# First pair of experts found by a product with one-hot tables, its weights loaded earlier, and the last gathers summed on DVE

## The chip, the cores and the metric

The kernel runs on one core of one Trainium2 chip. The metric is the device time of one execution, from launch to end, in microseconds (us). Names of engines: PE (matmul), DVE (vector), ACT (scalar), POOL (GpSimd), SP (issues the weight transfers).

## What is computed

One layer of an encoder over 512 tokens of width 1024, all in f32:

```python
h1  = LN1(alpha*h + mix(h))             # attention and Mamba-2 branches
moe = sum over 2 chosen experts of 32:  w * (silu(h1 @ w_gate[e]) * (h1 @ w_up[e])) @ w_down[e]
ple = sigmoid(h1 @ w_ple_gate + b) * (p @ w_ple)
out = LN2(alpha*h1 + moe + ple)
```

Each token goes to one group (argmax) and to its two best experts there. An expert has `w_gate` and `w_up` (1024 x 256) and `w_down` (256 x 1024), 1 MB each: 96 MB for 32 experts.

## The kernel before

**The stages.** Projections and the two branches take the span to about 404 us. Then come the output projection ("mix", L1081), LN1, the transposes of h1, the router (L1096), and the expert loop. The change touches what lies behind 404 us.

**The expert loop** takes the 32 experts in 16 pairs, 64 row places for each expert, so 128 rows a pair. For pair p:
- POOL gathers the pair's rows of h1 from DRAM into `xg` by an indirect DMA (`rows_fetched`, L781); row numbers come from `info`.
- PE transposes them (`rows_turned_in`, L1145), ACT copies them to `xgT`.
- PE: `gate_up` (L1180, 32 instructions), then ACT's tanh and DVE's two products (`hidden`, L2040, L2043), PE's `act_t` (L1205), ACT's copy, PE's `down` (L1195).
- ACT and DVE copy the result to `eout` (L2071 is DVE's half), POOL stores the rows to `y_rows` in DRAM (L801).

PE's own order in a pair is gate_up(p), transposes of the rows of pair p+1, half a tile of embedding work, act_t(p), down(p). Rows that belong to no token are skipped in gather and store.

**The weights** lie in a ring of 12 slots of 1 MB: two pairs. SP issues them in order of pairs. The gate and up weights of pair p (4 MB) wait for gate_up(p-2), its down weights (2 MB) for down(p-2). For pairs 0 and 1 the slots are freed by the mix stage: SP waits for the end of the mix products (`s_pe_mix`, L648) ahead of all twelve.

**Which rows.** From the router's logits DVE makes the two choices of each token; PE multiplies them with triangular tables for each choice's rank in its expert (L1158 to L1160, bank "rk"); DVE turns the ranks into row numbers `rowsU` (L1973 to L2009), with a jump for experts that have more than 64 tokens. Then DVE works out what such overflow needs (`ctl`, L2013, 16 steps). POOL scatters token number and weight to `row_info` in DRAM (L769, 8 indirect DMAs), reads it back as `info` (L774), and only then gathers pair 0.

**The embedding term** (`ple`) has 16 tiles. A tile is `ple_gate` (L1125, 16 instructions, two halves) and `ple_in` (L1131), then DVE's `ple_sum` (L1949), ACT's tanh (L1468) and DVE's `ple_out` (L1956, L1961). Ten tiles stand ahead of the loop (`EARLY = 10`), six in it, half a tile a pair from pair 2.

**The end.** Pairs 0 to 14 leave their rows in `y_rows`. Pair 15 is combined by PE products with `last_rows` (L1218). POOL gathers each token's two rows from `y_rows` with `compute_op=ALU.add` straight onto `base` (L811, 8 DMAs, the second four each behind the first of its tile); DVE adds the products of pair 15 (L2064); LN2 follows.

Of the kernel before, what the change touches and what calls it, by code (L numbers as in the profile page):

```python
# [17 lines left out]
ALU = mybir.AluOpType  # L18
# [7 lines left out]
P = 128  # L26
# [87 lines left out]
EARLY = 10  # L114
LATE_FROM = 2
NO_TOKEN = 4 * ROWS

# [6 lines left out]
def psum_plan(sems):  # L124
# [89 lines left out]
    for n in range(EARLY):  # L214
        if n == EARLY - 1:
            for b in range(2):
                unit(("xf", b), 1, ("xgT_sb", b + 1))
        unit(("pl", n), 1, ("pp_read", n + 1))
        if n == RANKS_AFTER:
            unit("rk", 1, ("rk_read", 1))  # L220
# [15 lines left out]
    last = {}  # L236
    for b in range(8):
        for s, v in holder[b]:
            last[s.name] = (s, max(v, last.get(s.name, (s, 0))[1]))
    return place, list(last.values())  # L240


def block_kernel(nc, aps, out):
    with ExitStack() as ctx:
# [104 lines left out]
        xg = [shaped(R_A + 3072 + D * b, "p (k n) -> p k n", k=KD, n=P) for b in range(2)]  # L349
        xgT = [shaped(r, "p (k t) -> p k t", k=KD, t=P) for r in (R_X, R_A)]  # L350
        eactT = shaped(R_A + 1024, "p (b k t) -> p b k t", b=2, k=2, t=P)
        eout = shaped(R_Y, "p (b n) -> p b n", b=2, n=D)
# [42 lines left out]
        for c in range(2):  # L395
            rv[8 + c] = token_info[:, :, c, 0].bitcast(F32)
        storeU = ctx.enter_context(nc.sbuf_tensor("storeU", [P, PAIRS], U32))
        rowsU = ctx.enter_context(nc.sbuf_tensor("rowsU", [P, 2 * NT], U32))
        ctl = ctx.enter_context(nc.sbuf_tensor("ctl", [P, EXTRA + 2], I32))
# [16 lines left out]
        s_base_ready = sem("base_ready")  # L416
        s_bple_in = sem("bple_in")
# [19 lines left out]
        s_h1_ready = sem("h1_ready")  # L437
        s_h1_st = sem("h1_st")
# [62 lines left out]
        s_rk_read = sem("rk_read")  # L501
# [39 lines left out]
            s_rk_read, s_rt_read, s_sc_read, s_seg_read, s_st_read, s_xt_read, s_yT_read, s_ya_read,  # L541
# [6 lines left out]
        xg_in = [sem(f"xg_in{b}") for b in range(2)]  # L548
        plan, plan_last = psum_plan(sems)
# [38 lines left out]

        block = ctx.enter_context(nc.Block())
# [3 lines left out]
        def _(sp):  # L593
# [25 lines left out]
            def gate_up_weights(p):  # L619

                for half in range(2):
                    for w, t in ((0, wg), (1, wu)):
                        slot = expert_slot(p % 2, half, w)
                        if p < 2:
                            name, value = MOE_FREED[slot]
                            sp.wait_ge(sems[name], value)
                        elif half == w == 0:
                            sp.wait_ge(s_gu_mm, p - 1)
                        src = t[p * 2 + half].rearrange("(p k) f -> p k f", p=P)
                        sp.dma_start(ring[:, slot], src).then_inc(slot_in[slot], 16)  # L630

            def down_weights(p):

                for half in range(2):
                    slot = expert_slot(p % 2, half, 2)
                    if p < 2:
                        name, value = MOE_FREED[slot]
                        sp.wait_ge(sems[name], value)
                    elif half == 0:
                        sp.wait_ge(s_y_mm, p - 1)  # L640
                    src = wd[p * 2 + half].rearrange("(p k) n -> p k n", p=P)
                    sp.dma_start(ringN[:, slot], src).then_inc(slot_in[slot], 16)
# [9 lines left out]
            for i in range(NT):  # L652
                sp.wait_ge(s_h1_ready, i + 1)
                sp.dma_start(h1_dram[i * P:(i + 1) * P], h1_words[:, i, :]).then_inc(s_h1_st, 16)
            gate_up_weights(1)
# [1491 lines left out]
```

## Time and profile before

| | us |
|---|---|
| median of 3 runs (lowest, highest) | 821.24 (820.75, 822.28) |
| profiled execution, its own time | 820.64 |
| its span, first to last instruction | 818.6 |
| PE busy | 739.7 (90%) |
| DVE / ACT / POOL busy | 403.5 / 191.0 / 162.2 |

The times below are from the profiled execution, counted from the start of its span; 2.04 us of its time lie outside the span. The chain of work that ended last is 63% PE, 23% DMA and 8% DVE. The mean granted TensorE clock is 0.976 of full speed.

### The profile page before, as it was taken

The page shows a single profiled execution, that of the slowest core. Times are in us where ns is not written, and L with a number is a line of the kernel's source. Part 1 is how long each engine was busy: PE and PEld are TensorE (multiplying, and loading weights), DVE is VectorE, ACT ScalarE, POOL GpSimd, SP SyncE. Part 2 cuts the span into 40 slices and gives each one's busy share as a digit, 9 for nine tenths or more (in the row PEclk, how much of TensorE's full clock was granted, in tenths as well). Part 3 has the DMA queues.
Part 4 walks back from the last instruction along what each step waited for, and adds up shares of the span by engine and source line. Part 5 has one row for each costly group of instructions (what it writes and reads, how often), then busy time and mean ns, then how long its engine had stood idle before and what let it go on. Part 6 is the DMA issues. An engine that isn't in the chain of part 4 may idle for free.

```text
span 818.6 us, 9489 instructions
## 1 busy us (share of the span) xinstructions
PE 739.7 (90%) x3703; PEld 499.5 (61%) x3703; DVE 403.5 (49%) x742; ACT 191.0 (23%) x335; POOL 162.2 (20%) x117
## 2 busy tenths in 40 slices
PE   5999999999999999999999999689987989798761
PEld 2898789998888887558644698434443434343220
DVE  6598956677678888372245676111211102101217
ACT  4212424555232322410000241021211112111121
POOL 4924680000222240000000004101101100111152
PEclk9999999999999999999999999899999999999986
DMA  9797223111112141423220499179999999999592
GB/s 310 278 385 174 62 93 104 52 52 53 52 52 70 40 97 52 180 102 125 82 77 0 171 403 300 32 304 422 419 419 422 418 421 419 419 414 421 226 199 110
DMA packets 61814, 172.55 MB, mean 211 GB/s; under 512 B 17125, under 2 KB 39855, under 8 KB 47946
## 3 DMA queue, kind: packets, MB, share of 16 engines
q1 hardware_dynamic: 52324, 141.79, 45.9%
q0 software_dynamic: 8752, 28.01, 10.7%
q10 hardware_dynamic: 694, 2.14, 0.7%
q8 instruction: 31, 0.51, 0.3%
q14 instruction: 13, 0.11, 0.0%
HBM read 155.52 MB, written 24.67 MB: 220 GB/s over the span
## 4 chain that ended last, share of the span: by engine, by line
PE 63%; DMA 23%; DVE 8%; issue 2%; POOL 1%; SPq 1%; ACT 1%; POOLq 0%; DVEq 0%
PE psum L853 30%; DMA ring<-in_w_exp_up_dram 15%; PE psum L1180 9%; PE psum L1081 7%; PE psum L1062 3%; DMA ring<-in_w_in_dram 3%; PE psum L1195 2%; DMA arena<-y_rows,rowsU 2%; PE psum L1011 2%; PE psum L1031 1%; PE psum L961 1%; PE psum L1125 1%; PE psum L930 1%; DMA row_info<-token_info,rowsU 1%; PE psum L948 1%
## 5 line engine op out<-in xcount | busy, mean ns | idle before, releaser
L853 PE MATMUL psum<-ring_r 128*128 128x512 f32 (+1 forms) x832 | 215.4, 346 | 3.2 <-DVE arena_r L1597 1.7
L853 PEld LDWEIGHTS psum<-ring_r 128*128 128x128 f32 x832 | 146.2, 193 | 24.3 <-issue 3.0
L853 PE MATMUL psum<-arena_r,ring_r 128*128 128x512 f32 (+1 forms) x416 | 141.4, 377 | 0.0
L1180 PE MATMUL psum<-ring,arena 128*64 128x512 f32 x512 | 116.7, 609 | 21.8 <-DMA ring<-in_w_exp_up_dram 19.8
L1291 ACT COPY arena<-psum 128x512 f32<-128x512 f32 (+4 forms) x104 | 58.3, 578 | 243.0 <-PE psum L1088 110.6
L730 POOL TENSOR_TENSOR ring_r<-ring,ring_r 128x2048 fp32r<-128x2048 f32 x16 | 73.8, 4620 | 204.4 <-ACT ring_r L1291 204.4
L1180 PEld LDWEIGHTS psum<-ring,arena 128*64 128x64 f32 x512 | 42.9, 140 | 94.3 <-issue 92.0
L853 PEld LDWEIGHTS psum<-arena_r,ring_r 128*128 128x128 f32 x416 | 79.7, 192 | 13.7 <-issue 0.5
L2040 DVE SCALAR_TENSOR_TENSOR arena<-arena,psum 128x256 f32<-128x256 f32 x16 | 9.8, 612 | 131.4 <-ACT arena L1479 131.4
L1195 PE MATMUL psum<-ring,arena 128*64 128x512 f32 x256 | 62.5, 633 | 6.1 <-issue 5.6
L1125 PE MATMUL psum<-arena 128*128 128x256 f32 x256 | 60.5, 387 | 0.0
L801 POOL DMA_INDIRECT y_rows<-arena,storeU x15 | 15.0, 999 | 214.8 <-DVE arena L2071 214.8
L1081 PE MATMUL psum<-ring,arena 128*128 128x512 f32 x128 | 55.2, 593 | 1.6 <-DVE arena L1879 1.6
L1125 PEld LDWEIGHTS psum<-arena 128*128 128x128 f32 x256 | 48.6, 195 | 6.3
L1291 ACT CAST ring_r<-ring 128x2048 fp32r<-128x2048 f32 x22 | 41.8, 1899 | 15.1 <-DMA ring<-in_w_in_dram 12.8
L2071 DVE COPY arena<-psum 128x512 f32<-128x512 f32 x16 | 11.1, 692 | 68.6 <-PE psum L1195 68.6
L1081 PEld LDWEIGHTS psum<-ring,arena 128*128 128x128 f32 x128 | 24.2, 190 | 32.1 <-issue 30.1
L1195 PEld LDWEIGHTS psum<-ring,arena 128*64 128x64 f32 x256 | 19.8, 145 | 39.2 <-issue 39.2
L853 PE MATMUL psum<-ring_r,arena_r 128*128 128x256 f32 (+1 forms) x144 | 41.4, 295 | 0.0
L1479 ACT ACTIVATE arena<-psum 128x256 f32<-128x256 f32 x16 | 6.1, 384 | 128.0 <-PE psum L1180 128.0
L1062 PE MATMUL psum<-arena,ring 128*128 128x512 f32 x64 | 27.6, 592 | 0.0
L853 PEld LDWEIGHTS psum<-ring_r,arena_r 128*128 128x128 f32 (+1 forms) x144 | 26.1, 181 | 2.1
(272 smaller groups left out, 883.9 us busy)
## 6 DMA issues: line engine op xcount, KB each, us to landing
ring<-in_w_exp_gate_dram SPq DMA_DIRECT2D x32, 1024.0 KB, 17.3
ring<-in_w_exp_up_dram SPq DMA_DIRECT2D x32, 1024.0 KB, 20.1
ring<-in_w_exp_down_dram SPq DMA_DIRECT2D x32, 1024.0 KB, 20.7
ring<-in_w_in_dram SPq DMA_DIRECT2D x18, 1024.0 KB, 5.2
y_rows<-arena POOLq DMA_DIRECT2D x12, 1024.0 KB, 17.0
ring<-in_w_out_ssd_dram SPq DMA_DIRECT2D x4, 1024.0 KB, 6.5
ring<-in_w_out_dram SPq DMA_DIRECT2D x4, 1024.0 KB, 5.1
arena<-in_w_ple_gate_dram SPq DMA_DIRECT2D x4, 1024.0 KB
```

The costliest lines, as they stand in the source:

```text
L730: g.tensor_tensor(lo, ring[:, SLOT_OF[seq]], hi.bitcast(F32), ALU.subtract).then_inc(s_w_lo, 1)
L801: g.indirect_dma_start(out=y_dram, out_offset=bass.IndirectOffsetOnAxis(ap=storeU[:, p:p + 1], axis=0), in_=eout[:, p % 2, :], in_offset=N ...
L853: t = mm(o, a, b, start=(first and j == 0), stop=(last and j == 2))
L1011: t = mm(o[:, m * P:(m + 1) * P], dta[:, c, hh:hh + 1].broadcast_to([P, P]), upper, start=True, stop=True)
L1062: t = mm(o, ringN[:, s, j % 2, n * P:(n + 1) * P], yaT[:, j, :], start=(j == 0), stop=(j == 3))
L1081: t = mm(o, mixT[:, k, i * P:(i + 1) * P], ringN[:, s, k % 2, b * 512:(b + 1) * 512], start=(k == 0), stop=(k == KD - 1))
L1125: mm(ple_bank(n)[:, 0:PS], h1T[:, i, k, :], pgw[s][:, k, :], start=(k == 0), stop=(k == KD - 1))
L1180: t = mm(psum[sides[half], parity, :], xgT[parity][:, k, sides[half]], ring[:, s:s + 2, k, :], start=(k == 0), stop=(k == KD - 1))
L1195: t = mm(psum[sides[half], 4 + b, :], eactT[:, parity, k, sides[half]], ringN[:, s, k, b * 512:(b + 1) * 512], start=(k == 0), stop=(k == 1))
L1291: return nc.scalar.copy(dst, src)
L2040: v.scalar_tensor_tensor(e, by_k(eth[:, u % 2, :]), 1.0, by_k(hg), ALU.add, ALU.mult).then_inc(s_eact_a, 1)
L2071: v.tensor_copy(eout[:, u % 2, 512:1024], psum[:, 5, :]).then_inc(signal, 1)
```

## The change

1. **Pair 0's rows.** Behind the rank product DVE works out row numbers without the jump (ranks of 64 and more are moved far away by `FAR`), then two tables `first_hot` of 128 x 512: row number equal to 0..127. PE multiplies them with `tokw` (weight and token number of each choice): 8 products with 2 columns into a bank "first". DVE copies them to `first_w` and `first_token`. POOL gathers pair 0 by `first_token`, ahead of the scatters to `row_info`. The final `rowsU` come behind that; both choices are worked out in one instruction (128 x 256).
2. **Order of loads.** SP issues eight of the twelve slots of pairs 0 and 1 before the mix products end (six behind `s_pe_ys`, two behind `s_ys_read`), and the other four behind `s_pe_mix`. The stores of h1 stand between.
3. **Embedding.** `EARLY` is 5; eleven tiles go into the loop by the table `LATE`: (n, half) after gate_up, after act_t and after down.
4. **One `xg`.** `xg` is now one buffer in place of two. `rows_fetched(p+2)` stands behind the store of pair p on POOL, and waits for the transposes of pair p+1. `eout` and other buffers move.
5. **The end.** POOL's eight last gathers go to ring slots 6, 7, 9, 10 without addition, behind `s_gu_mm` = 16; DVE adds them to `base` (`back_added`, 8 additions of 128 x 1024), the first four ahead of its copy of pair 15's result.

```diff
-EARLY = 10
-LATE_FROM = 2
+FIRST_AFTER = 2
+EARLY = 5
+FAR = 4 * ROWS
+LATE = {0: (((5, 1),), ((6, 0),), ((6, 1),)), 1: (((7, 0),), (), ((7, 1),))}
+LATE.update({p: (((6 + p, 0),), ((6 + p, 1),), ()) for p in range(2, 6)})
+LATE.update({p: (((12 + (p - 6) // 2, p % 2),), (), ()) for p in range(6, 14)})
...
             sp.wait_ge(s_pe_ya, KD)
             gate_slice(1)
+            weights_in(0, (2, 3, 4, 5))
+            weights_in(1, (0, 1))
             sp.wait_ge(s_ys_read, KD)
             gate_slice(0)
+            weights_in(1, (4, 5))
+            for i in range(NT - 1):
+                sp.wait_ge(s_h1_ready, i + 1)
+                sp.dma_start(h1_dram[i * P:(i + 1) * P], h1_words[:, i, :]).then_inc(s_h1_st, 16)
             sp.wait_ge(s_pe_mix, 2 * NT)
             sp.dma_start(wple, aps["w_ple"][0].rearrange("(k p) n -> p k n", p=P)).then_inc(s_wsmall_in, 16)
-            gate_up_weights(0)
-            down_weights(0)
+            weights_in(0, (0, 1))
...
+            def rows_fetched(p):
+                pool.wait_ge(s_xT_mm, 2 * p)
+                tokens = row_info[:, 2 * p + 1:2 * p + 2] if p else first_token[:, :]
+                g.indirect_dma_start(
+                    out=xg.rearrange("p k n -> p (k n)"), out_offset=None, in_=h1_dram,
+                    in_offset=bass.IndirectOffsetOnAxis(ap=tokens, axis=0),
+                    bounds_check=S - 1, oob_is_err=False).then_inc(s_xg_in, 16)
+            pool.wait_ge(s_h1_st, 16 * NT)
+            pool.wait_ge(s_first_read, 1)
+            rows_fetched(0)
+            pool.wait_ge(s_rows_ready, 1)
...
             for p in range(LAST):
-                if p + 2 <= LAST:
-                    rows_fetched(p + 2)
-                else:
+                if p == LAST - 1:
                     pool.wait_ge(s_pe_pl, 4 * NT)
...
                     out=y_dram, out_offset=bass.IndirectOffsetOnAxis(ap=storeU[:, p:p + 1], axis=0), in_=eout[:, p % 2, :],
                     in_offset=None, bounds_check=ROWS - 1, oob_is_err=False).then_inc(y_st[p % 2], 16)
+                if p + 2 <= LAST:
+                    rows_fetched(p + 2)
...
-            pool.wait_ge(s_base_ready, 4 * NT)
+            pool.wait_ge(s_gu_mm, PAIRS)
...
-                        out=base[:, i, :], out_offset=None, in_=y_dram,
+                        out=back(i, c), out_offset=None, in_=y_dram,
...
+                        bounds_check=ROWS - 1, oob_is_err=True).then_inc(y_gath[i], 16)
-                        bounds_check=ROWS - 1, oob_is_err=True, compute_op=ALU.add).then_inc(y_gath[i], 16)
...
+                if n == FIRST_AFTER:
+                    pe.wait_ge(s_onehot_ready, 2)
+                    o = opened("first", 2)
+                    for i in range(NT):
+                        for c in range(2):
+                            t = mm(o, first_hot[c][:, i, :], tokw[:, i, c, :], start=(i == c == 0), stop=(i == NT - 1 and c == 1))
...
+            link(v.tensor_scalar(t5, ranks, float(CAP), float(FAR), ALU.is_ge, ALU.mult))
+            rows_by_choice(rowf)
+            for c in range(2):
+                v.tensor_tensor(first_hot[c], iota_c.unsqueeze(1).broadcast_to([P, NT, P]),
+                                rowf[:, :, c:c + 1].broadcast_to([P, NT, P]), ALU.is_equal).then_inc(s_onehot_ready, 1)
+            ple_sum(1)
+            ple_out(0)
...
+            dve.wait_ge(s_pe_rk, 2)
+            link(v.tensor_copy(first_w, bank("first", 1)))
+            v.tensor_copy(first_token[:, :], bank("first", 2)[:, 1:2]).then_inc(s_first_read, 1)
...
+            for n in range(2, EARLY):
+                ple_sum(n)
+                ple_out(n - 1)
+            ple_out(EARLY - 1)
...
-            for n in range(EARLY):
-                if n == EARLY - 1:
-                    rows_copy(0, 0, True)
+            for n in range(EARLY - 1):
                 ple_tanh(n)
+            rows_copy(0, 0, True)
+            ple_tanh(EARLY - 1)
...
+            for i in range(NT):
+                back_added(i, 0)
             out_half((s_last_y, 1), 16 * (LAST // 2), LAST % 2, s_last_y)
             for i in range(NT):
-                dve.wait_ge(y_gath[i], 32)
+                back_added(i, 1)
                 added(i, (s_last_mm, i + 1), s_last_added)
```

POOL from the row information on, before. L774 reads `info` back, L781 gathers rows of h1, L801 stores a pair's result:

```order
L774 DMA info<-row_info 128x24x2 [waits w_row]
L781 DMA arena<-h_rows,info 128x1024 [waits w_row,h1_st,pe_pl]
L781 DMA arena<-h_rows,info 128x1024
L781 DMA arena<-h_rows,info 128x1024 [waits xT_mm,store_ready]
L801 DMA y_rows<-arena,storeU 3072x1024 [waits y_dve,y_act]
L781 DMA arena<-h_rows,info 128x1024 [waits xT_mm]
```

The same place in the changed kernel (L789 gathers, L805 reads back, L818 stores):

```order
L789 DMA arena<-h_rows,first_token 128x1024 [waits xT_mm,first_read,h1_st]
L800 DMA row_info<-token_info,rowsU 3072x2 [waits rows_ready]
L800 DMA row_info<-token_info,rowsU 3072x2 x7
L805 DMA info<-row_info 128x24x2 [waits w_row]
L789 DMA arena<-h_rows,info 128x1024 [waits xT_mm,w_row]
L818 DMA y_rows<-arena,storeU 3072x1024 [waits y_dve,y_act,store_ready]
L789 DMA arena<-h_rows,info 128x1024 [waits xT_mm]
```

Before, three gathers stand ahead of the first store, so the gather behind the store of pair p fetches pair p+3; now two do, and the one behind that store fetches pair p+2.

PE from the rows of pair 0 to the end of pair 0, before (L1145 transposes, L1125 and L1131 embedding, L1180 gate_up, L1205 act_t, L1195 down):

```order
L1145 MATMUL psum<-arena 128x128 [waits rk_read,xg_in0]
L1125 MATMUL psum<-arena 128x256 [waits pgw_in0,pp_read]
L1180 MATMUL psum<-ring,arena 64x512 [waits slot_in3,slot_in1,slot_in4,slot_in0,xgT_sb,pp_read]
L1145 MATMUL psum<-arena 128x128 [waits xgT_sb,xg_in1]
L1205 MATMUL psum<-arena 128x128 [waits eact_sb]
L1195 MATMUL psum<-ring,arena 64x512 [waits aT_sb,slot_in5,slot_in2]
L1180 MATMUL psum<-ring,arena 64x512 [waits slot_in10,slot_in9,xgT_sb,slot_in7,slot_in6]
```

The same stretch of the changed kernel (L1174 transposes, L1155 and L1158 embedding, L1216 gate_up, L1241 act_t, L1231 down):

```order
L1174 MATMUL psum<-arena 128x128 [waits h1T_read,xg_in]
L1155 MATMUL psum<-arena 128x256 [waits rows_ready,pgw_in1]
L1216 MATMUL psum<-ring,arena 64x512 [waits slot_in3,slot_in4,slot_in1,xgT_sb,slot_in0,first_read]
L1155 MATMUL psum<-arena 128x256 x4
L1158 MATMUL psum<-arena 128x256 x2
L1241 MATMUL psum<-arena 128x128 [waits pp_read,eact_sb,xgT_sb]
L1155 MATMUL psum<-arena 128x256 [waits pp_read,pgw_in1]
L1231 MATMUL psum<-ring,arena 64x512 [waits aT_sb,slot_in5,slot_in2]
L1155 MATMUL psum<-arena 128x256 x4
L1158 MATMUL psum<-arena 128x256 x2
L1174 MATMUL psum<-arena 128x128 [waits pp_read,xgT_sb,xg_in]
L1216 MATMUL psum<-ring,arena 64x512 [waits slot_in9,slot_in10,slot_in7,xgT_sb,slot_in6,pp_read]
```

In pair 0 three half tiles of embedding work have come between, and the transposes for pair 1 moved from behind gate_up(0) to behind down(0).

## Rows read from the trace of the kernel before

**Rows 1.** The page: GB/s moved, in 40 equal slices of 20.5 us.
```profile
GB/s 310 278 385 174 62 93 104 52 52 53 52 52 70 40 97 52 180 102 125 82 77 0 171 403 300 32 304 422 419 419 422 418 421 419 419 414 421 226 199 110
```

**Rows 2.** Stretches: busy us of each engine, clock, DMA share, GB/s.
```profile
514.00:516.00 2.00, 0.00 (x0) 0.00 (x0) 0.42 (x1) 0.00 (x0) 0.39 (x1) 1.00 0.00 0
...
620.00:640.00 20.00, 17.25 (x85) 7.67 (x81) 1.98 (x3) 2.41 (x5) 2.01 (x2) 1.00 1.02 419
```

**Rows 3.** The chain that ended last, in order of time: start, us, what.
```profile
502.09 7.42 DMA row_info<-token_info,rowsU
509.80 4.93 DMA info<-row_info
...
515.61 3.46 DMA arena<-h_rows,info
...
528.79 7.11 PE psum L1180 x32
```

**Rows 4.** Timeline of PE: gate_up of pairs 6 and 15, start, us, last releaser.
```profile
616.80 7.09 PE L1180 MATMUL psum<-ring,arena 128*64 128x512 f32 x32 [2.47 <-DMA ring<-in_w_exp_up_dram]
...
769.26 7.09 PE L1180 MATMUL psum<-ring,arena 128*64 128x512 f32 x32 [0.86 <-DMA ring<-in_w_exp_up_dram]
```

**Rows 5.** Timeline, pairs 7 and 8, 643 to 664 us.
```profile
643.16 1.03 PE L1131 MATMUL psum<-arena 128*128 128x256 f32 x4
...
647.87 0.69 DVE L2071 COPY arena<-psum 128x512 f32<-128x512 f32 x1 [1.79 <-PE psum L1195]
...
649.43 1.00 POOL L801 DMA_INDIRECT y_rows<-arena,storeU  x1 [14.39 <-DVE arena L2071]
...
650.73 1.01 POOL L781 DMA_INDIRECT arena<-h_rows,info  x1 [0.30 <-issue]
...
656.48 1.09 PE L1145 MATMUL psum<-arena 128*128 128x128 f32 x8
...
657.41 1.89 PE L1125 MATMUL psum<-arena 128*128 128x256 f32 x8
...
659.14 0.38 PE L1205 MATMUL psum<-arena 128*128 128x128 f32 x2
...
660.13 3.65 PE L1195 MATMUL psum<-ring,arena 128*64 128x512 f32 x16 [0.61 <-issue]
```

**Rows 6.** DMA landing after issue: line L781 in 516.5:525 and in 500:800, then L801.
```profile
DMA to landing us min/median/max: 3.3/3.5/3.5
DMA to landing us min/median/max: 3.3/10.2/11.7
DMA to landing us min/median/max: 4.6/8.3/10.0
```

**Rows 7.** Timeline, 482 to 499 us.
```profile
482.55 3.70 PE L1125 MATMUL psum<-arena 128*128 128x256 f32 x16
...
483.50 0.29 DVE L1973 COPY arena<-psum 128x128 f32<-128x128 f32 x1
...
492.18 0.18 DVE L2013 TENSOR_SCALAR_CACHE_REDUCE arena<-arena 128x32 f32<-128x32 f32 x1
...
493.01 1.09 POOL L769 DMA_INDIRECT row_info<-token_info,rowsU  x1 [87.16 <-DVE rowsU L2009]
...
496.53 0.17 DVE L2019 CAST ctl<-arena 128x17 int32<-128x17 f32 x1
...
498.22 0.42 DVE L1949 TENSOR_TENSOR arena<-psum,arena 128x256 f32<-128x256 f32 x1
```

**Rows 8.** Timeline of the end, 775 to 804 us.
```profile
777.38 1.58 POOL L811 DMA_INDIRECT arena<-y_rows,rowsU  x1 [0.31 <-issue]
...
787.64 0.69 DVE L2071 COPY arena<-psum 128x512 f32<-128x512 f32 x1 [9.61 <-PE psum L1195]
...
797.79 1.22 DVE L2064 TENSOR_TENSOR arena<-arena,psum 128x1024 f32<-128x1024 f32 x1 [1.28 <-DMA arena<-y_rows,rowsU]
...
803.46 0.21 DVE L1579 BATCH_NORM_AGGREGATE arena<-arena 128x2 f32<-128x12 f32 x1
```

More of the change, by code:

```diff
@@ L235, in psum_plan @@
         at += banks
[L236 to L240, printed above, removed]
+    return place, holder
 def block_kernel(nc, aps, out):
@@ L547, in block_kernel @@
         y_st = [sem(f"y_st{b}") for b in range(2)]
[L548 to L549 removed]
+        s_xg_in = sem("xg_in")
+        plan, holders = psum_plan(sems)
         def bank(key, n=512, banks=1):
@@ L1219, in combine @@
                 t.then_inc(signal, 1)
-            for s, v in plan_last:
-                pe.wait_ge(s, v)
             for p in range(PAIRS):
                 q = p // 2
+                after_gate, after_act, after_down = LATE.get(p, ((), (), ()))
+                if p < 2:
+                    freed(p)
                 gate_up(q, p % 2, 2 * p + 2)
+                for n, half in after_gate:
+                    ple_half(n, half)
+                if 0 < p < LAST:
+                    rows_turned_in(p + 1)
                 if p == LAST:
                     break
-                rows_turned_in(p + 1, False)
-                late = EARLY + (p - LATE_FROM) // 2
-                late = late if p >= LATE_FROM and late < 4 * NT else None
-                if late is not None:
-                    if p % 2 == 0:
-                        pe.wait_ge(s_pp_read, late)
-                    ple_gate(late, range(4 * (p % 2), 4 * (p % 2) + 4))
+                if p == 0:
+                    freed(3, 4, 5)
                 act_t(p, p % 2, p, s_aT_mm)
-                if late is not None and p % 2:
-                    ple_in(late)
+                for n, half in after_act:
+                    ple_half(n, half)
                 if p == LAST - 1:
@@ L1241, in _ @@
                 down(p, q, p % 2, (s_aT_sb, p + 1), s_y_mm)
+                for n, half in after_down:
+                    ple_half(n, half)
+                if p == 0:
+                    rows_turned_in(1)
             pe.wait_ge(s_last_rows, 3)
@@ new lines, in _, with rows_by_choice @@
+            ranks, count = bank("rk", 128).rearrange("p (i n) -> p i n", i=NT), bank("rk", 160)[:, 128:160]
+            per_e = lambda r: r.unsqueeze(1).broadcast_to([P, NT, NE])
+            oh12, both = (shaped(R_A + 5120 + NT * NE * j, "p (c i n) -> p c i n", c=2, i=NT, n=NE) for j in (1, 3))
+            def rows_by_choice(out):
+                link(v.tensor_tensor(t5, t5, ranks, ALU.add))
+                link(v.tensor_tensor(t5, t5, per_e(first_row), ALU.add))
+                link(v.tensor_tensor(both, oh12, t5.unsqueeze(1).broadcast_to([P, 2, NT, NE]), ALU.mult))
+                link(v.tensor_reduce(out.rearrange("p i c -> p c i"), both, AX.X, ALU.add))
@@ L1982, in _ @@
-                link(ins)
-            more, csum = cnt[1], [cnt[2], cnt[3]]
-            link(v.tensor_scalar(more, count, float(CAP), None, ALU.is_gt))
-            for b in range(2, S // CAP):
-                link(v.scalar_tensor_tensor(more, count, float(CAP * b), more, ALU.is_gt, ALU.add))
+                link(v.tensor_tensor(store_f[q], count[q, half:NE:2], row_of[q, half:half + 1].broadcast_to([CAP, PAIRS]),
+                                     ALU.is_gt))
+            dve.wait_ge(s_pe_rk, 2)
@@ L2078, in _ @@
                     break
-                late = EARLY + (p - LATE_FROM) // 2
-                if p >= LATE_FROM and p % 2 and late < 4 * NT:
-                    ple_sum(late)
-                    ple_out(late)
+                for n in ple_done(p, 0, 1):
+                    ple_sum(n)
+                    ple_out(n)
                 if p == LAST - 1:
@@ L2089, in _ @@
                 out_half((s_y_mm, p + 1), 16 * q, p % 2, s_y_dve)
+                for n in ple_done(p, 2):
+                    ple_sum(n)
+                    ple_out(n)
             pairs = dve.value_load(ctl[0:1, EXTRA + 1:EXTRA + 2], min_val=0, max_val=MORE_PAIRS)
```

216 lines of the change are left out of this document (111 added, 105 removed).

## The prediction

> **What bounds the kernel now.** I read the page, then the chain of waits, then stretches, then the timeline of one pair. From slice 27 to 37 the page shows some 420 GB/s in every slice [rows 1], and the stretch view a DMA share of 1.02 [rows 2]: the expert weights come as fast as the DMA engines give. gate_up starts at 616.8 (pair 6) and 769.3 (pair 15), each time released by an "up" weight [rows 4]. Pair 14's gate_up starts at 750.6 by the same view, so eight pairs take (750.6 - 616.8) / 8 = **16.7 us each**. Six slots in 16.7 us are 2.8 us a slot: 11.2 for gate and up, 5.6 for down, with a pair's gather and store in it. Ahead of the loop the weights stand still: 0 GB/s at 514 to 516 [rows 2], while the chain goes through the scatter of row information (landed 509.5), its read-back (514.7) and the gather of pair 0 (519.1); gate_up(0) starts at 528.8 [rows 3]. The change shortens that chain. What I ask is whether the 26 us at its start survive 15 pairs, and which wait ends last in each pair then.
>
> **One pair, before** [rows 5]. down(7) ends about 647.8; the copy takes 0.7, POOL's store starts at 649.4 (+1.6), its gather at 650.7 (+2.9). From issue to landing a gather takes 10.2 in the median, at most 11.7, and 3.5 when nothing else moves [rows 6, 2]. PE's work: gate_up 7.1, half an embedding tile 1.9, its `ple_in` 1.0, transposes 1.1, act_t 0.4, down 3.65.
>
> **Part 1: the start of the loop.** Before, DVE read the ranks at 483.5 [rows 7]. Now one `ple_sum` less (0.45 with its gap) and one small copy more (0.2): 483.25. Then three operations of 128x128 (0.29 and a gap, 0.32 each [rows 7]), two of 128x256 (0.45), two of 128x512 (0.7): 3.3, so 486.5. PE is in tile 2 until 486.9 (482.55 + 4.35 for a tile [rows 7, 5]). The eight products are not in the trace; between 8 x 2 instructions at act_t's 0.19 (3.0) and at a weight load's pace of 0.12 (1.9) I take 1.9, since they have two columns: 488.8. Two copies 0.4, as long from DVE to POOL as before the first scatter (0.9 [rows 7]), and 3.5: pair 0's rows land at 494. PE does tiles 3 and 4 (8.7) and reaches the transposes at 497.6. But ACT has `ple_tanh(3)` ahead of the copies of pair 0's rows, and DVE gives it `ple_sum(3)` only behind all its row work. From first_token (489.5) to `rowsU` 5.0: 8.6 before, from the ranks to 492.15 [rows 7], less the counts (nine operations at 0.2 and their gaps, 2.5), which now stand ahead, and less four operations saved (1.1): 494.5. `ctl` 4.5 [rows 7], store numbers 0.7, two sums and one `ple_out` 1.8: 501.5. Tanh 0.4 and two copies 1.2: **gate_up(0) at 503.3**, 25.5 us earlier. The slots are full then: eight are loaded under the mix, which ends at 460 and waits for none of them; if that cover were gone, the load before (all landed by 509) would still be in time for pairs 0 and 1.
>
> **Part 2: pairs 0 and 1.** gate_up(0) ends at 510.4. (5,1) 2.8, act_t 0.4, then (6,0) waits for DVE's and ACT's end of tile 5 in the same bank: 514.8 to 516.7; down to 520.3; (6,1) to 523.1. Then the transposes of pair 1 need its gather: the scatters start at 495.4, the last is issued 9.1 later (504.5 [rows 3, 7]). It landed 7.4 later before, with weights moving beside it; now they rest, so between 3.5 and 7.4; I take 4: 508.5. The read-back takes 4.9 [rows 3]: 513.5. The weights of pair 2 begin to move about 512, so it may end late. The gather then lands 3.5 to 10.2 after 514.4; I take 524.3. Transposes and copies 2.2: **gate_up(1) at 526.5** (542.3 before, by the same timeline). Pair 1 has 7.1 + 1.9 + 1.1 + 0.4 + 0.7 + 3.65 + 2.8 = 17.7: gate_up(2) at 544.2.
>
> **Part 3: the gather, one pair later.** With one `xg`, the gather behind the store of pair p fetches pair p+2 and not p+3. PE needs it behind gate_up(p+1), 7.1 after down(p). It is issued 2.9 after down(p) and lands, under load, at 13.2. From landing to the end of down: transposes, copies, down, 6.1. A pair would take 13.2 + 6.1 = **19.3**, and for pairs 2 to 5, which have 2.9 of embedding behind act_t less 0.8 hidden by the copies, 21.3. Weights alone allow 16.7. At 19.3 the weight queue runs empty (16.7 of work in 19.3), and it does so before the next gate_up ends, that is while the gather is under way; and with an idle queue a gather takes 3.5. So the period settles between. Following the queue pair by pair (gate and up for 11.2 from 1.6 after gate_up, then down for 5.6; a gather that meets the empty queue lands about 2 after it runs dry) pairs 6 on alternate between 15.9 and 19.2, mean 17.5; I take 17.4, and 17.8 for pairs 2 to 5. For these PE's own work is already 7.1 + 1.9 + 1.1 + 0.4 + 2.9 + 3.65 + gaps = 17.2, against 14 before, when they had half a tile or none.
>
> The Trainium skill, "DMA: Bandwidth & Descriptors", section "Queues, rings and completion order", says that each DMA engine takes turns between queues and changes only after a whole packet of descriptors. By that rule a gather pays a wait of one weight packet per turn while weights are queued and none otherwise; rows 6 agree (10.2 and 3.5), and the sum with it is the one here. By the median alone, always paid, pair 15 would come 29 us later than now.
>
> So gate_up(6) starts at 544.2 + 4 x 17.8 = 615.4 (616.8 now), gate_up(14) at 615.4 + 8 x 17.4 = 754.6 (750.6), pair 14 has 18.0 with the tables of the last pair (18.6 before): gate_up(15) at **772.6**, 3.3 later than now. The whole start is spent by then: on pair 1's rows, on six pairs of extra embedding work, and on some 0.7 a pair of gather.
>
> **Part 4: the end.** POOL's eight gathers now wait for gate_up(15), 7.9 after its start, where they began 6.1 after it: 1.8 later. An issue takes 1.3 [rows 5] and no longer 1.9 [rows 8], so the last is issued 17.0 after gate_up(15)'s start and lands about 21 (eight of 0.5 MB at some 400 GB/s keep that pace). DVE's four first additions (1.2 to 1.3 each) lie under down(15). Behind its copy (at 18.4 [rows 8]) it has eight operations of 1.25, statistics 3.3, a wait of 0.6 for PE: it ends 33.0 after gate_up(15), where it was 34.4 [rows 8]. Gain 1.3, between 0 and 4.
>
> **The sum**, against the profiled execution's 820.64: +3.3 - 1.3 = +2.0; against the median of 821.24, **823.2 us**. A change under 0.2% (1.6 us) can't be told from none; this one is 0.24%.
>
> **Rivals.**
> 1. *The gather is in time (faster).* From pair 6 on it decides whether a gather lands within 16.7 - 6.1 - 2.9 = 7.7 of its issue, 2.5 less than the median now. For it: 3.5 with an idle queue, and after pair 1 the weights are no longer behind, all slots stay full. Against: at 16.7 a pair the queue is never empty, and then rows 6 show nothing below 9.6. With 17.2 for pairs 2 to 5 and 16.7 to 16.9 after: gate_up(15) at 544.2 + 68.8 + 134.4 + 18.0 = 765.4, -3.9 - 1.3, **816**. If rows of pair 1 are early as well (525), 814.5.
> 2. *The gather always pays* 10.3: 544.2 + 4 x 21.3 + 8 x 19.3 + 19 = 802.8, +33.5 - 1.3, **853**.
> 3. *The read-back of row information starves* beside pair 2's weights, which move without a pause from 512 to 529. Then it ends about 531, the gather at 536, gate_up(1) at 538: 11.5 more, **835**.
> 4. *The weight stream stays full from gate_up(0) on*, as it does now from gate_up(0) to pair 15: 25 us gained, **795**. Against: pair 1 can't start before 525, and pairs 1 to 5 need over 17 us of PE each, so slots come free too late. I leave it 2 in 100.
>
> **How the numbers follow.** My forecast's case, 819.6 to 829, has 0.45; rival 1 0.28; rival 2 0.13; rival 3 0.12; rival 4 0.02. Within the first case 0.16 lies within 1.6 us of the median, 0.02 below, 0.27 above. Faster: 0.28 + 0.02 + 0.02 = 0.32; same 0.16; slower 0.27 + 0.13 + 0.12 = 0.52. The range reaches from 813 (rival 1 with its early pair 1 and the end's best bound) to 839 (rival 3 with 0.3 more a pair), leaving out rival 2's and rival 4's bulk and little else. The first case alone: 819.6 to 829.
>
> **What would show it.** The first indirect gather at about 490.5 and gate_up(0) at 503; the wait of ACT's first copy of rows on the tanh of tile 3; the first pair's gap at 523 to 526 on PE, and a dip of GB/s there. In pairs 2 to 5 a period near 17.8, in pairs 6 on PE's transposes (L1174) released by DMA of h_rows, by 1 to 3 us, and DMA share under 1. gate_up(6) near 615, gate_up(15) near 773. I am wrong if L1174 never waits, if the gather's median landing is still 10 with a period of 16.7, or if gate_up(1) starts behind 530.

## The result, and the profile of the changed kernel

The changed kernel takes **838.87 us** in the median of 4 runs (835.31 to 844.42), the kernel before 821.25. The ratio is 1.020, with a 95% interval of 1.017 to 1.024: slower by 2.0%, where 0.24% had been forecast. The profiled execution took 835.46 us, its span 833.7; its mean granted clock is 0.963, where it was 0.976.

The page of the changed kernel: granted clock in tenths and GB/s, in 40 slices of 20.8 us.

```profile
PEclk9999999999999999999999999999998988989885
...
GB/s 306 282 376 161 84 75 95 51 52 51 51 51 101 51 51 51 177 117 136 200 354 50 277 127 164 324 386 385 368 317 346 394 320 414 341 365 378 154 202 101
```

Where the kernel before moved some 420 GB/s in every slice of the loop [rows 1], no slice of the loop is full now: 317 to 414, and from slice 31 to 37 the clock drops in four of the seven. The stretch view of the changed kernel (busy us of each engine, clock, DMA share, GB/s):

```profile
514.00:516.00 2.00, 0.80 (x4) 0.75 (x5) 0.93 (x3) 0.68 (x2) 0.82 (x1) 1.00 1.01 393
...
530.00:535.00 5.00, 5.00 (x28) 2.90 (x25) 1.27 (x2) 0.38 (x1) 0.00 (x0) 1.00 0.27 89
...
620.00:640.00 20.00, 17.00 (x70) 7.44 (x68) 1.96 (x3) 2.41 (x5) 2.37 (x3) 0.83 0.90 343
640.00:660.00 20.00, 17.93 (x87) 8.33 (x83) 3.25 (x6) 2.62 (x6) 2.34 (x3) 1.00 0.97 376
660.00:680.00 20.00, 14.60 (x60) 7.06 (x62) 1.97 (x3) 2.41 (x5) 2.02 (x2) 0.83 0.86 342
```

At 514 to 516, where nothing moved before [rows 2], weights run now. At 620 to 640 the DMA share is 0.90 where it was 1.02 [rows 2]: the weights no longer bound the loop. The start, from the timeline of the changed kernel (start, us, engine and line; L789 gathers rows, L805 reads `info` back, L1174 are the transposes of rows, L1216 is gate_up):

```profile
490.75 1.08 POOL L789 DMA_INDIRECT arena<-h_rows,first_token  x1 [84.42 <-issue]
...
503.74 7.09 PE L1216 MATMUL psum<-ring,arena 128*64 128x512 f32 x32 [3.10 <-issue]
...
508.89 1.49 POOL L805 DMA_DIRECT2D info<-row_info  x1 [2.64 <-DMA row_info<-token_info,rowsU]
...
515.18 1.26 POOL L789 DMA_INDIRECT arena<-h_rows,info  x1 [4.80 <-DMA info<-row_info]
...
523.41 1.09 PE L1174 MATMUL psum<-arena 128*128 128x128 f32 x8
```

gate_up(0) starts 25.05 us earlier than before [rows 3], gate_up(1) at 525.56, 16.7 earlier. Then the lead goes. By the same view gate_up(6) starts at 616.54 (616.80 before [rows 4]), and gate_up(15) at 784.36 (769.26 [rows 4]), which is 15.1 late. From there to the last instruction both kernels take 49.3. So the 15.1 us of the span are lost between pairs 6 and 15.

One long pair and one short one, from the timeline of the changed kernel (L818 stores pair 7, then the gather for pair 9; L1241 is act_t, L1231 down):

```profile
654.74 1.00 POOL L818 DMA_INDIRECT y_rows<-arena,storeU  x1 [14.41 <-DVE arena L2128]
656.04 1.01 POOL L789 DMA_INDIRECT arena<-h_rows,info  x1 [0.31 <-issue]
...
666.62 1.97 PE L1174 MATMUL psum<-arena 128*128 128x128 f32 x8 [4.72 <-DMA arena<-h_rows,info]
...
668.38 0.63 PE L1241 MATMUL psum<-arena 128*128 128x128 f32 x2
...
669.70 5.00 PE L1231 MATMUL psum<-ring,arena 128*64 128x512 f32 x16 [0.68 <-issue]
...
684.61 1.09 PE L1174 MATMUL psum<-arena 128*128 128x128 f32 x8 [0.26 <-DMA arena<-h_rows,info]
685.54 0.38 PE L1241 MATMUL psum<-arena 128*128 128x128 f32 x2
687.16 3.65 PE L1231 MATMUL psum<-ring,arena 128*64 128x512 f32 x16 [1.24 <-issue]
```

In pair 8 PE waits 4.72 us for the gather. Its transposes then take 1.97 and not 1.09 [rows 5], act_t 0.63 and not 0.38, and down 5.00 and not 3.65. 1.97 against 1.09 is the mark of 1.2 GHz in place of 2.4: the stretch view gives a granted clock of 0.50 from 666.6 to 668.6 and of 1.00 from 684.6 to 685.7. In pair 9 the wait is 0.26 and all three stand at their old times. From pair 6 to 13 the distance from one gate_up to the next is 19.7, 16.7, 21.6, 16.1, 21.2, 16.6, 20.6, 15.9: a mean of (764.94 - 616.54) / 8 = 18.55 (764.94 is gate_up(14)), where the forecast had 17.4 and the kernel before 16.7. What waits for the gathers, and their landing, in the view of line L789:

```profile
PEld psum L1174: 33.9, 14
PE psum L1174: 27.9, 12
...
DMA to landing us min/median/max: 4.5/7.8/10.5
```

The end, from the timeline of the changed kernel (L2128 is DVE's copy of pair 15's result, L1625 its last statistics; before, that copy stood at 787.64 and the last statistics at 803.46 [rows 8]):

```profile
797.36 0.66 PE L1241 MATMUL psum<-arena 128*128 128x128 f32 x2 [5.96 <-issue]
...
804.05 0.69 DVE L2128 COPY arena<-psum 128x512 f32<-128x512 f32 x1 [0.71 <-PE psum L1231]
...
818.60 0.21 DVE L1625 BATCH_NORM_AGGREGATE arena<-arena 128x2 f32<-128x12 f32 x1
```

### The profile page after: what moved, and what is told of

Its sections match the earlier page's. It is cut to its first block, busy times and chain, and to the rows that moved or that the text cites. A ratio compares the mean times of both kernels' runs of the same rounds, so it can differ in the third digit from the quotient of the medians.

```text
span 833.7 us, 9539 instructions
## 1 busy us (share of the span) xinstructions
PE 748.4 (90%) x3719; PEld 502.7 (60%) x3719; DVE 415.4 (50%) x748; ACT 189.3 (23%) x335; POOL 159.3 (19%) x121
## 4 chain that ended last, share of the span: by engine, by line
PE 69%; DMA 16%; DVE 6%; issue 4%; POOL 2%; ACT 1%; SPq 0%; POOLq 0%; DVEq 0%
PE psum L878 30%; DMA arena<-h_rows,info 13%; PE psum L1231 8%; PE psum L1106 7%; PE psum L1155 4%; PE psum L1087 3%; DMA ring<-in_w_in_dram 3%; PE psum L1216 3%; PE psum L1174 3%; PE psum L1036 2%; POOL y_rows L818 2%; PE psum L1056 1%; DVE arena L2128 1%; PE psum L986 1%; PE psum L1158 1%
## 5 line engine op out<-in xcount | busy, mean ns | idle before, releaser
L1216 PE MATMUL psum<-ring,arena 128*64 128x512 f32 x512 | 112.9, 593 | 4.2 <-issue 3.1
L1216 PEld LDWEIGHTS psum<-ring,arena 128*64 128x64 f32 x512 | 39.9, 137 | 73.1 <-issue 71.8
L1231 PE MATMUL psum<-ring,arena 128*64 128x512 f32 x256 | 67.9, 677 | 9.2 <-issue 9.2
L1155 PE MATMUL psum<-arena 128*128 128x256 f32 x256 | 62.3, 390 | 1.4 <-DVE arena L2003 1.4
L818 POOL DMA_INDIRECT y_rows<-arena,storeU x15 | 15.1, 1005 | 234.4 <-DVE arena L2128 234.4
L1155 PEld LDWEIGHTS psum<-arena 128*128 128x128 f32 x256 | 47.2, 192 | 20.1 <-issue 14.6
L2128 DVE COPY arena<-psum 128x512 f32<-128x512 f32 x16 | 11.1, 691 | 88.2 <-PE psum L1231 88.2
L1231 PEld LDWEIGHTS psum<-ring,arena 128*64 128x64 f32 x256 | 21.0, 156 | 47.2 <-issue 47.2
L1174 PE MATMUL psum<-arena 128*128 128x128 f32 x128 | 22.4, 332 | 27.9 <-DMA arena<-h_rows,info 27.9
L1174 PEld LDWEIGHTS psum<-arena 128*128 128x128 f32 x128 | 17.9, 169 | 34.1 <-DMA arena<-h_rows,info 33.9
```

Of the source, the lines that this page charges most:

```text
L818: g.indirect_dma_start(out=y_dram, out_offset=bass.IndirectOffsetOnAxis(ap=storeU[:, p:p + 1], axis=0), in_=eout[:, p % 2, :], in_offset=N ...
L1155: mm(ple_bank(n)[:, 0:PS], h1T[:, i, k, :], pgw[s][:, k, :], start=(k == 0), stop=(k == KD - 1))
L1174: t = tr(o[:, k * P:(k + 1) * P], xg[:, 4 * b + k, :], ident)
L1216: t = mm(psum[sides[half], parity, :], xgT[parity][:, k, sides[half]], ring[:, s:s + 2, k, :], start=(k == 0), stop=(k == KD - 1))
L1231: t = mm(psum[sides[half], 4 + b, :], eactT[:, parity, k, sides[half]], ringN[:, s, k, b * 512:(b + 1) * 512], start=(k == 0), stop=(k == 1))
L2128: v.tensor_copy(eout[:, u % 2, 512:1024], psum[:, 5, :]).then_inc(signal, 1)
```

## The experiments

Ratios are to the kernel before on the same chip, whose medians were 824.16, 824.22 and 823.56 us in the three groups of runs. "Theory" in the quoted texts is each time what that text says it is. S6 and the like mean the start of gate_up(6).

### Two row buffers, all else as changed

Which part of the 2.0% is the missing second `xg`? This version has one at another place for odd pairs from 3 on, so that the gather behind the store of pair p fetches pair p+3 again.

```diff
+        xg_of = lambda p: xg_y if p >= 3 and p % 2 else xg_a
...
-                if p + 2 <= LAST:
-                    rows_fetched(p + 2)
+                for f in ((2,), (3, 4))[p] if p < 2 else (p + 3,):
+                    if f <= LAST:
+                        rows_fetched(f)
```

> The changed kernel with a second buffer for gathered rows in the words of R_Y (free once tile 7 of the embedding is done), used by odd pairs from 3 on; behind the store of pair p POOL again gathers pair p+3 (from p = 1). Theory A (the late gather sets the period, and its waits let the clock fall): PE's transposes no longer wait for h_rows from pair 4 on, pairs 6 to 14 fall from 18.5 us to 16.7 to 17.2, gate_up(15) from 784 to 762 to 768, time 815 to 821. Theory B (the embedding work in the loop is what costs): pairs 2 to 5 stay at 17 to 18 and nothing else moves, time 835 or more.

Measured: 804.74 us (804.1 to 807.8), ratio 0.975 [0.972, 0.978]. It was run once more with the next group:

> The kernel with two buffers once more, as the base for the three that follow on the same chip. All theories: 2.2 to 2.8% less than the kernel before.

Measured: 805.42 us (803.32 to 808.14), ratio 0.977 [0.975, 0.980]. This version beats both kernels. Theory A has the cause, but its 815 to 821 is 10 us too slow. The second profile, two stretches, then the line of its gathers (L793):

```profile
640.00:660.00 20.00, 19.06 (x96) 8.81 (x94) 2.67 (x4) 2.91 (x6) 3.42 (x4) 1.00 1.02 421
660.00:680.00 20.00, 18.76 (x92) 9.29 (x89) 3.57 (x7) 3.01 (x7) 2.65 (x3) 1.00 1.02 420
```

```profile
PEld psum L1179: 1.2, 1
PE psum L1179: 0.8, 1
...
DMA to landing us min/median/max: 4.4/10.2/11.3
```

The gathers land no earlier than in the kernel before (10.2 in the median, as in [rows 6]), later even than in the changed kernel (7.8). PE yet waits 0.8 us for them in all, against 27.9, since each is issued a pair ahead. The weights run at 1.02 again. Pairs 3 to 5 take 16.06 and pairs 6 to 10 14.9 in the mean, less than the 16.7 that the weights need: PE draws on slots that were loaded ahead. From pair 11 on it has caught up with them (16.9, 16.2, 17.4). The one buffer, with the later gather that it forces, costs 0.043 of 824, about **35 us**; the rest of the change gains some 19.

In this version PE comes to the transposes of pair 1's rows without a wait. Those rows had landed at 521.4 (issued at 513.90, landing 7.5 later by the view of L793). gate_up(0) takes 10.02 here, behind 3.09 us without work, where it took 7.09 behind 3.10 in the changed kernel:

```profile
504.46 10.02 PE L1221 MATMUL psum<-ring,arena 128*64 128x512 f32 x32 [3.09 <-issue]
...
527.03 1.04 PE L1179 MATMUL psum<-arena 128*128 128x128 f32 x8
```

### The kernel before, with the gather moved alone

```diff
-                if p + 2 <= LAST:
-                    rows_fetched(p + 2)
...
+                if p + 2 <= LAST:
+                    rows_fetched(p + 2)
```

The call moves from ahead of the store of pair p to behind it; both buffers stay.

> The kernel before with one thing changed: the gather of pair p+2 stands behind the store of pair p on POOL, both buffers kept. Theory A: every pair from 1 on waits for its rows, mean period 18 to 19 us instead of 16.7, with some pairs at half clock; time 845 to 857. Theory B (embedding work in the loop costs, the gather is hidden behind the wait for weights): 821 to 826.

Measured: 872.42 us (868.66 to 873.59), ratio 1.056 [1.052, 1.061]. Theory A's sign, but 15 us more than its upper end. Two of its pairs, transposes (L1145) in the timeline of PE:

```profile
594.53 1.97 PE L1145 MATMUL psum<-arena 128*128 128x128 f32 x8 [6.77 <-DMA arena<-h_rows,info]
...
632.09 1.09 PE L1145 MATMUL psum<-arena 128*128 128x128 f32 x8 [2.48 <-DMA arena<-h_rows,info]
```

From pair 2 on every pair waits 2.2 to 7.8 us; in nine of these fourteen the transposes take 1.97. This forecast, though it counted some pairs at half clock, falls short in the same direction as the one for the change. Both buffers are there in this version, so what costs is the late issue.

### PE kept busy ahead of the wait

If half-rate work after a wait is a part of the loss, keeping PE busy might avoid it. The changed kernel with 16 transposes of the identity into an unused bank:

```diff
+                if 6 <= p < LAST:
+                    for _ in range(16):
+                        tr(psum[:, 3, 256:384], ident, ident)
```

> The changed kernel with 16 transposes of the identity (2.1 us, into unused words of a bank) ahead of the transposes of the gathered rows in pairs 6 to 14. If the clock's fall in the long waits is part of the cost: granted clock 1.00 through the loop, transposes 1.09 and down 3.65 in every pair, long pairs 19.2 instead of 20.8 and short ones 17.3 instead of 16.3, time 1 to 4 us less than the changed kernel. If the clock costs nothing: the short pairs' extra work is added alone, 4 to 9 us more.

Measured: 836.19 us (832.64 to 837.01), ratio 1.014 [1.011, 1.017], where the changed kernel stood at 1.020 on another chip. That would be a gain, so both went on one chip:

> The changed kernel, unaltered, as the base for the run with filler on the same chip. Ratio to the kernel before 1.017 to 1.024, as first measured. In pairs 6 to 13 gate_up starts again 16 and 21 us apart by turns, mean 18.5, and the transposes of the longer pairs take 1.97 us and not 1.09.

> The changed kernel with 16 idle transposes (2.1 us of PE) ahead of the transposes of rows in pairs 6 to 14. Theory A (the fall of the granted clock after a wait is a part of the loss): it stays under the changed kernel on the same chip by 0.3 to 0.9% (3 to 7 us), with transposes of 1.09. Theory B (the difference of the first two looks came from the chips): the same as the changed kernel within 0.2%, or slower by the added PE work (9 x 2.1 = 19 us at most).

Measured: changed kernel 839.27 us (835.6 to 843.84), ratio 1.019 [1.016, 1.022]; with filler 842.1 us (836.51 to 844.69), ratio 1.021 [1.018, 1.024]. The difference is 0.2% with intervals of 0.3% to each side: no gain. Theory A's forecast of this experiment falls, B's stands. The changed kernel's own second profile (838.13 us) is less even than had been expected: from pair 6 to 13 the distances are 15.1, 22.1, 16.5, 23.7, 14.8, 23.0, 15.0, 22.4, a mean of 19.07 and not 18.5, and in two of its four longest pairs only a part of the transposes is slow (1.38 and 1.27).

Why the filler brings nothing, the rows of the second filler run say (a pair that waited 2.92, one that waited 4.28):

```profile
667.01 1.09 PE L1174 MATMUL psum<-arena 128*128 128x128 f32 x8 [2.92 <-DMA arena<-h_rows,info]
...
669.27 5.30 PE L1231 MATMUL psum<-ring,arena 128*64 128x512 f32 x16 [0.94 <-issue]
```

```profile
706.77 1.97 PE L1174 MATMUL psum<-arena 128*128 128x128 f32 x8 [4.28 <-DMA arena<-h_rows,info]
708.53 0.63 PE L1241 MATMUL psum<-arena 128*128 128x128 f32 x2
709.85 5.49 PE L1231 MATMUL psum<-ring,arena 128*64 128x512 f32 x16 [0.68 <-issue]
```

After 2.92 the transposes still run at 1.09 but down takes 5.30; after 4.28 all three are slow. The filler doesn't keep the clock up when the gather is that late, and it makes the short pairs long (17.4 against 16.3). In the first filler run pairs 8, 10 and 12 waited 2.2 to 2.5, with transposes of 1.09 or 1.10. Two of them took 18.9 and 18.6; in pair 10, behind a wait of 2.18, down still took 6.39 and the pair 21.4. So the loss at 1.2 GHz is read from durations, and no run here separates it from the wait that brings it.

### Gathers beside lighter weights

Are the gathers late because of the weights beside them? The changed kernel, but from pair 2 on a transfer brings only the first eighth of a gate or up slot and the first half of a down slot, a quarter of the bytes. The rest of the experts' weights from pair 2 on is left out; the products run over what was in the ring.

```diff
+                        if p >= 2:
+                            view, src = view[:, 0:1], src[:, 0:1]
```

> The changed kernel with one buffer, but from pair 2 on each weight transfer brings only its first part (128 KB of a gate or up slot, 512 KB of a down slot, a quarter of the bytes; the rest of a slot keeps old weights, so the experts' results are not the reference's). If the gather is late because weights run beside it: it lands 3.5 to 5 us after issue, PE's transposes do not wait from pair 3 on, pairs 6 to 14 take 14.4 to 15.6 us, time 796 to 808. If it is late because it stands behind POOL's own store: landing stays above 7, periods 16 and more, time above 815.

Measured, in two runs: 796.28 us (796.02 to 796.54), ratio 0.966 [0.964, 0.970]. The landing of its gathers:

```profile
DMA to landing us min/median/max: 3.5/4.3/5.7
```

4.3 in the median where it was 7.8, and one wait of 1.8 for them, in pair 14. With one buffer a gather is in time if the weights leave it room. The periods are 16.06 in pairs 2 to 5 and 14.5 and 15.6 by turns behind them: this is PE's own work, and it is under the weights' 16.7.

### The old order of loads

The changed kernel with SP's order of the kernel before:

```diff
-            weights_in(0, (2, 3, 4, 5))
-            weights_in(1, (0, 1))
...
-            weights_in(1, (4, 5))
...
             sp.wait_ge(s_pe_mix, 2 * NT)
...
-            weights_in(0, (0, 1))
+            weights_in(0, (0, 1, 3, 4))
+            weights_in(0, (2, 5))
```

> The changed kernel with SP's old order of loads (all twelve slots behind the mix, stores of h1 in between). If the loads under the mix only fill a cover: gate_up(0) stays at 504 and the time is within 1.6 us. If they carry the early start: the stores of h1 land at 489 and later transfers run beside the weights, so the first gather lands up to 7 us later, gate_up(0) 0 to 5 us and gate_up(1) 3 to 10 us later, time 3 to 10 us more.

Measured: 852.94 us (847.85 to 855.15), ratio 1.035 [1.031, 1.039]: 12 us above the changed kernel by the ratios, where 3 to 10 had been expected. gate_up(0) doesn't move (503.84), its weights are in time. But the small transfers of row information now run beside weights:

```profile
514.51 1.49 POOL L802 DMA_DIRECT2D info<-row_info  x1 [8.16 <-DMA row_info<-token_info,rowsU]
...
524.53 1.05 POOL L786 DMA_INDIRECT arena<-h_rows,info  x1 [8.54 <-DMA info<-row_info]
...
532.41 1.97 PE L1171 MATMUL psum<-arena 128*128 128x128 f32 x8 [8.77 <-DMA arena<-h_rows,info]
```

The read-back starts 5.6 later than in the changed kernel and is waited for 3.7 longer, and S2 is 555.28 (542.97 with the early loads). The same was done with two buffers:

> The version with two row buffers, but with SP's order of loads as in the kernel before. With one buffer the old order cost 12 us at gate_up(2) and 1.4% at the end. Theory A (the start now counts in full, since nothing behind it takes it back): slower than the two-buffer version by 8 to 13 us, 813 to 818 us, gate_up(1) near 535 to 540. Theory B (the weights, as the last bound in the late pairs, catch up on a late start as they did in the kernel before): within 3 us of 805.

Measured: 813.28 us (813.02 to 816.71), ratio 0.988 [0.985, 0.991], 9 us above the two-buffer version by the ratios. S2 is 553.32 against 546.63, S15 762.46 against 755.69: in these profiles 6.7 us of late start reach the last pair in full. Theory A.

### The old end, and an earlier copy of pair 0's rows

Both on the two-buffer version. The first puts the gathers of the end back to `compute_op=ALU.add` behind `s_base_ready`:

```diff
-            pool.wait_ge(s_gu_mm, PAIRS)
+            pool.wait_ge(s_base_ready, 4 * NT)
...
-                        bounds_check=ROWS - 1, oob_is_err=True).then_inc(y_gath[i], 16)
+                        bounds_check=ROWS - 1, oob_is_err=True, compute_op=ALU.add).then_inc(y_gath[i], 16)
```

> Two buffers, and the end as before the change (gathers add onto base, DVE adds only pair 15's products). Prediction's step on the end: the new end gains 1.3 us, so this one is 1.3 us slower than with two buffers alone (gate_up(15) to last instruction 50.6 and more). Theory C (the new end's gain is eaten because the engines restart later behind the skipped loop while the gathers run: PE sat 6.0 us ahead of act_t(15) where it sat 3.2): within 0.8 us of it, PE's wait ahead of act_t(15) back at 3.2.

Measured: 805.63 us (803.92 to 808.22), ratio 0.978 [0.976, 0.980]: no difference from 0.977. From gate_up(15) to the last instruction it takes 49.7, against 49.7 and 49.2 in the two profiles with the new end; the 50.6 of the prediction's step isn't reached. Theory C's time came true and its cause did not, for PE's pause ahead of act_t(15) is there with the old end as well, and not back at 3.2:

```profile
769.84 0.66 PE L1246 MATMUL psum<-arena 128*128 128x128 f32 x2 [6.24 <-issue]
```

The second takes ACT's copies of pair 0's rows ahead of `ple_tanh(2)`:

```diff
-            for n in range(EARLY - 1):
+            for n in range(EARLY):
+                if n == 2:
+                    rows_copy(0, 0, True)
                 ple_tanh(n)
-            rows_copy(0, 0, True)
-            ple_tanh(EARLY - 1)
```

> Two buffers, and ACT's copies of pair 0's rows ahead of the tanh of embedding tile 2 instead of behind tile 3's. If the start of gate_up(0) were what counts: it starts at 501 instead of 504 to 505, and the time falls by 2 to 3 us. If pair 1's rows (scatter, read-back, gather) set the early pairs: gate_up(0) is 3 us earlier, gate_up(1) stays within 1 us of 526 to 530, time within 1.6 us.

Measured: 808.76 us (808.33 to 810.48), ratio 0.982 [0.980, 0.985]: slower by 0.5% though gate_up(0) is 3.0 earlier (501.42), which neither expectation had. Its read-back and the gather of pair 1:

```profile
508.51 1.49 POOL L809 DMA_DIRECT2D info<-row_info  x1 [1.43 <-DMA row_info<-token_info,rowsU]
...
518.93 1.05 POOL L793 DMA_INDIRECT arena<-h_rows,info  x1 [8.93 <-DMA info<-row_info]
```

The weights of pair 2 are issued at 508.64, when gate_up(0) ends, and now run beside the whole read-back: it takes 4.9 us more (8.93 against 4.02 of waiting in the two-buffer version), transposes(1) wait 5.92 at 1.2 GHz, and S2 is 549.01 against 546.63. gate_up(1) starts at 529.87, as late as in the two-buffer version (529.21): here the rows of pair 1 bound it, there it was PE's own work, with the slow gate_up(0) in it.

## Why the prediction was right in sign and short in size

**Parts 1 and 2 held in their times.** First gather 490.75 (490.4), gate_up(0) 503.74 (503.3), read-back issued 508.89 (508.5), transposes(1) 523.41 (524.3), gate_up(1) 525.56 (526.5), gate_up(2) 542.97 (544.2). The dip in GB/s had been put at 523 to 526, where 330 moved; it stands at 530 to 535 (89). The early loads were costed at nothing, "if that cover were gone ... still in time for pairs 0 and 1". That is true of the slots, but it was the wrong thing to ask: their worth is 12 us with one buffer and 9 with two, since the row information then travels alone. Rival 3 had this price (11.5), for a starved read-back, and it is the old load order that brings it. An earlier gate_up(0) starves the read-back too (4.9 more), but S2 is only 2.4 later for it.

**Part 3, pairs 2 to 5, came near, in part by luck.** S6 is 616.54 (615.4). The four pairs took 18.4 each and not 17.8. PE's own work in them had been costed 1.1 too high (17.2 for 16.06), and what fails from pair 6 on fails in pair 5 already: it took 21.74, with a wait of 3.79 and transposes of 1.96. The two errors work against each other.

**Part 3 from pair 6 on is the step that failed**, in size, and in one term above all: "From landing to the end of down: transposes, copies, down, 6.1". The gather is issued 2.9 behind down, as written, and lands 10.5 later in the pair above (10.2 assumed). The chain view of the changed kernel shows that pair and the next:

```profile
656.04 10.53 DMA arena<-h_rows,info
...
666.62 1.97 PE psum L1174 x8
...
669.70 5.02 PE psum L1231 x16
674.74 0.70 DVE arena L2128
...
677.58 6.99 DMA arena<-h_rows,info
```

From landing (666.57) to the end of down (674.72) it is 8.15, not 6.1: 2.05 more, because PE comes back from 4.72 us of waiting at 1.2 GHz. The short pair's 6.2 (684.57 to 690.81) is the forecast's. The turns of 15.9 and 19.2 were foreseen; measured are 16.3 and 20.8 (means of the four short and the four long ones of pairs 6 to 13), so 0.4 and 1.6 more, 1.0 a pair. The last 0.1 is what I had rounded away from 17.5. The Trainium skill, "TensorE: Matmul & The Clock Gate", section "What's actually happening", says that a monitor of PE's activity gives it 1.2 GHz when it has been idle and 2.4 GHz when it has been busy. The rows agree: behind 4.72 us without PE work the granted clock is 0.50 (666.6 to 668.6), behind 0.26 it is 1.00 (684.6 to 685.7). The price was in the timeline of the kernel before too, at its very first gather (granted clock 0.50 from 519.1 to 521):

```profile
519.11 1.97 PE L1145 MATMUL psum<-arena 128*128 128x128 f32 x8 [6.11 <-DMA arena<-h_rows,info]
```

I had taken transposes of 1.1 from a pair that didn't wait [rows 5] and used them in pairs that do.

The differences add up, against the profiled execution: +1.1 at S6, +9.2 in pairs 6 to 13, +1.4 in pair 14 (19.4 for 18.0, with a wait of 4.94), +1.3 at the end: 13.0. With 0.3 us less outside the span (1.8 for 2.04) that is the whole difference: forecast 820.64 + 2.0 = 822.6, measured 835.5. The median of the four runs lies another 3.4 above this execution; this account doesn't reach that part. The second profile of the changed kernel shows that the pairs from 6 on differ between executions (19.07 against 18.55).

The prediction prices a gather that always pays at 29 us for pair 15 in one place and at 33.5 in another; its own terms give 33.5 with 10.3 and some 32 with 10.2. No term of the forecast rests on either.

**That a gather's landing depends on the queue beside it held.** Landing in the changed kernel goes between 6.8 and 10.5, by turns; it is 10.2 with the weights full and 4.3 with light ones. The case "the gather is in time" (rival 1) is what two buffers or light weights give, not one buffer beside full weights. Rival 4's 795 was priced for a full weight stream; with two buffers the time is 805. Pairs 0 and 1 take 24.75 and 17.42 there, where they took 13.5 and 13.4 before: the embedding work has moved into them, and gate_up(0) takes 10.02. Pair 1's rows, which rival 4's "against" named, cause no wait in that version.

**PE's own work was costed too high.** 17.2 a pair for pairs 2 to 5 is 16.06 in pairs 3 to 5 of the two-buffer version, where nothing waits. The durations of neighbouring rows can't be summed, for each overlaps the next, as in the timeline of the changed kernel:

```profile
553.10 0.38 PE L1241 MATMUL psum<-arena 128*128 128x128 f32 x2
553.32 1.89 PE L1155 MATMUL psum<-arena 128*128 128x256 f32 x8
555.05 1.03 PE L1158 MATMUL psum<-arena 128*128 128x256 f32 x4
```

553.10 + 0.38 ends 0.16 behind the start of the next row, and so on. Seven such rows of a pair (pair 4) sum to 17.07 and take about 16.1. I had added gaps where there are overlaps.

**Part 4 gave nothing.** DVE's work from its copy to its last statistics is as forecast: 818.81 - 804.05 = 14.8 (14.6). The copy stands 19.7 behind gate_up(15)'s start, not 18.4: PE took 5.96 us to come to act_t(15) where it took 3.24 before (779.59, by the same view). Of that 2.7, 1.3 reaches the copy (the first instruction of down follows 0.4 sooner, and down takes 5.39 for 6.33), and the 1.3 gained is lost by it. In all profiles of versions of the changed kernel the pause is 5.9 to 6.6, with old gathers at the end and with light weights too, and it is 3.0 to 3.2 in the two versions of the kernel before. So neither the gathers nor the traffic make it; ahead of act_t(15) stands a loop over further pairs whose body is skipped. The DMA view, asked in stretches of 0.1 us, shows what differs there: blocks of instructions (queue q8, one packet of 0.02 MB each). Before, one block moves 5.1 us behind the start of gate_up(15), and act_t(15) starts 5.2 later. In the changed kernel one moves at 4.7 and a second at 7.7, and act_t(15) starts 5.3 behind the second. All eleven profiles of versions of the changed kernel have two blocks there, both of the kernel before one. So the longer pause goes with one more block of instructions to load; no run here changes the code to show that it is the cause.

## What to carry to other kernels

A transfer that is issued one step ahead of its use has to be measured under the full load of the other queues; if it is late there, add to the wait the half-rate work that follows it. Before a prefetch gives up its second buffer, compare issue to landing (10.2 here) with the time from issue to use (some 6 in pair 8: issued at 656.04, PE ready at 661.9), since one buffer was worth more (35 us) than all that was gained beside it. Small transfers on which the next step hangs should go out before the big stream is started, even if the stream could already run.

## What was not expected of the hardware

- In the first profile of the changed kernel the transposes ran at 1.2 GHz after every wait of 3.2 us or more (3.2 to 4.9, five times: 1.93 to 1.97), and in four of the five down as well (4.4 to 5.6 us, not 3.65). In pair 8 that made 2.05 us on top of a wait of 4.72. It isn't a fixed price: in the second profile five waits of 3.5 to 4.5 left transposes of 1.96, 1.97, 1.38, 1.27 and 1.97. After waits of 2.2 to 2.9 it went either way (2.44 before 1.97 and 2.48 before 1.09, both in the kernel before with the gather moved).
- The transfers of row information, 8 bytes an item, suffer beside weights almost as a gather of 0.5 MB does: POOL waited 8.5 to 9.2 us for the read-back where weights ran beside all of it, 4.8 and 5.5 in the two profiles where they began some 2 us into it, and 3.9 to 4.3 where they hardly ran.
- Behind a loop whose body is skipped, PE came back 3.0 to 3.2 us late in the kernel before and 5.9 to 6.6 in the changed one, with no releaser in the trace. In all these profiles a block of instructions moves 5 to 6 us ahead of its next work, and in those of the changed kernel another one some 3 us ahead of that.
